# Dilated attention with h resident in SBUF, each weight swept over all its tiles, and a new order in the latent stage

**Trace summary.** One profiled execution on the slowest core, in us unless ns is written; L12 is line 12 of the kernel. 1 busy time (PEld: TensorE's weight loads), 2 busy tenths in 40 slices (PEclk: granted clock), 3 DMA queues, 4 the chain that ended last, 5 costly groups with the idle time before them and its releaser, 6 DMA issues.

```text
span 4711.6 us, 80493 instructions; the slowest of 8 cores (4682.4 to 4711.6 us)
## 1 busy us (share of the span) xinstructions
PE 4378.8 (93%) x29968; PEld 2624.5 (56%) x29968; DVE 1832.0 (39%) x3333; ACT 1547.7 (33%) x2897; POOL 141.6 (3%) x241
## 2 busy tenths in 40 slices
PE   5868999997889797979999999999999999999998
PEld 4756556655555555545555555555555555555554
DVE  3434323331123222234752267224752267323762
ACT  2333566665212122223431144113431144113330
POOL 0000000000000000000000000000000000000000
PEclk8978899998999898989999999999999999999999
DMA  7744699998754535556566655676666755676554
GB/s 191 190 117 110 81 109 107 113 124 126 122 107 108 119 95 113 135 158 198 188 199 216 224 187 188 199 241 195 189 200 210 229 188 188 199 243 199 188 176 167
DMA packets 196768, 781.58 MB, mean 166 GB/s; under 512 B 29300, under 2 KB 50260, under 8 KB 183428
## 3 DMA queue, kind: packets, MB, share of 16 engines
q1 hardware_dynamic: 165876, 581.91, 38.3%
q0 software_dynamic: 30512, 194.53, 25.6%
HBM read 865.53 MB, written 138.96 MB: 213 GB/s over the span
## 4 chain that ended last, share of the span: by engine, by line
PE 84%; DMA 6%; DVE 3%; ACT 2%; SPq 2%; issue 2%; DVEq 0%; POOL 0%; ACTq 0%; POOLq 0%
PE wide L303 78%; PE bank L303 6%; SPq L111 2%; DMA w<-w_dil 2%; ACT sq L312 1%; DMA w<-w_gate_bf 1%; DVE h L318 1%; ACT pt L312 1%; DMA wctx<-w_lat 1%; DMA cs<-cosT 1%; DMA MOs<-os 1%; DMA h<-Hs 0%; DVE tm L318 0%; DMA x<-xT 0%; DVE on L677 0%
## 5 line engine op out<-in xcount | busy, mean ns | idle before, releaser
L303 PE MATMUL wide<-h,w 128*128 128x410 bf16 (+3 forms) x10736 | 1958.9, 341 | 59.7 <-DMA w<-w_dil 44.3
L303 PEld LDWEIGHTS wide<-h,w 128*128 128x128 bf16 x10736 | 1042.5, 98 | 938.9 <-issue 78.3
L303 PE MATMUL wide<-hid,wd 128*128 128x410 bf16 x3440 | 603.1, 336 | 0.7 <-DMA wd<-w_dn_bf 0.7
L318 DVE SCALAR_TENSOR_TENSOR ac<-u,vecs_sb,ac 128x410 f32<-128x410 f32 x860 | 552.5, 643 | 46.6 <-DVE ac L318 2.3
L312 ACT ACTIVATE ac<-u,vecs_sb 128x410 f32<-128x410 f32 x430 | 314.2, 731 | 538.4 <-DVE u L315 538.4
L303 PEld LDWEIGHTS wide<-hid,wd 128*128 128x128 bf16 x3440 | 334.9, 97 | 268.1 <-issue 1.1
L315 DVE TENSOR_TENSOR u<-wide,rs 128x410 f32<-128x410 f32 x430 | 251.3, 584 | 298.0 <-PE wide L303 240.9
L1045 ACT ACTIVATE pt<-wide,vecs_sb 128x1024 bf16<-128x1024 f32 x256 | 284.5, 1113 | 190.0 <-PE wide L303 180.1
L303 PE MATMUL wide<-qn,kh 128*128 128x512 bf16 (+1 forms) x960 | 317.6, 346 | 5.1 <-DVE vh L640 3.2
L303 PE MATMUL wide<-qp,kpe 128*128 128x512 bf16 (+1 forms) x960 | 315.4, 346 | 7.4 <-issue 7.4
L312 ACT ACTIVATE sq<-x 128x410 f32<-128x410 f32 (+1 forms) x166 | 138.4, 834 | 538.6 <-DVE x L315 524.7
(11 more groups left out here) (161 smaller groups left out, 3313.4 us busy)
## 6 DMA issues: line engine op xcount, KB each, us to landing
w<-w_up_bf SPq DMA_DIRECT2D x430, 512.0 KB, 3.8
w<-w_gate_bf SPq DMA_DIRECT2D x160, 512.0 KB, 4.5
wd<-w_dn_bf SPq DMA_DIRECT2D x80, 704.0 KB, 4.7
wd<-w_dn_bf SPq DMA_DIRECT2D x80, 672.0 KB, 4.6
w_up_bf<-w_up POOLq DMA_DIRECT2D x43, 1024.0 KB, 17.4
h<-Hs SPq DMA_DIRECT2D x41, 1024.0 KB, 10.5
w<-w_out_bf SPq DMA_DIRECT2D x80, 512.0 KB, 4.4
x<-xT SPq DMA_DIRECT2D x16, 2048.0 KB, 10.4
```

The costliest lines, as they stand in the source:

```text
L303: P.op("pe", lambda E: E.matmul(out_ap, lhsT=lhsT_ap, rhs=rhs_ap, start=start, stop=stop, **kw), reads=reads, writes=[out_T])
L318: P.op("dve", lambda E: E.scalar_tensor_tensor(out=out_ap, in0=in0, scalar=scalar, in1=in1, op0=op0, op1=op1), reads=reads, writes=[out_T])
```

**Timings so far.**

| what | value |
|---|---|
| time before, three runs | 4713.8, 4869.54, 4890.99 us |
| the profiled execution: time / span of its slowest core (core 6) | 4713.07 us / 4711.6 us |
| spans of the eight cores | 4682.4 to 4711.6 us |
| TensorE busy / VectorE / ScalarE / GpSimd | 93% / 39% / 33% / 3% |
| TensorE in the chain that ended last | 84% |
| granted clock, mean of core 6 | 0.96 |
| latent stage, latent attention, dilated stage, last stage (roughly) | 0 to 440, 440 to 1230, 1230 to 1940, 1940 to 4711 us |
| weight loads of the dilated stage (27 issued in 1150 to 1960 us): issue to landing, least / median / most | 5.5 / 23.0 / 49.9 us |
| wait of the first output projections for their input `mo<-MOs` | 17.2 us |
| one wait of TensorE for the eviction `vt`, in 1190 to 1960 us | 10.8 us |
| DMA share and rate in 600 to 700 us, latent attention | 0.94 and 106 GB/s |

**Computes.**

```python
h = rmsnorm(x, attn_norm_g)                       # x (4, 4096, 2048)
proj = h @ w_in                                   # one projection, cut into:
c_q, c_kv, k_pe, dq, dk, dv, ga, gb = jnp.split(proj, split_at, axis=-1)
gate_a, gate_b = sigmoid(ga + b_a), sigmoid(gb + b_b)
o_a = mla_attention(c_q, c_kv, k_pe, ...) @ w_o_mla        # 8 heads, dense causal
# 12 heads of 128 in 3 groups of 4; (window, dilation) = (128,1), (512,4), (2048,16)
# each query reads itself and the keys d, 2d, ..., window behind it, with ALiBi;
# the groups' outputs of one head slot are combined by their softmax denominators
o_b = dilated_attention(dq, dk, dv) @ w_o_dil              # (B,S,4 slots * 128)
x = x + (gate_a * o_a + gate_b * o_b) @ w_out
h2 = rmsnorm(x, ffn_norm_g)
up, gate = causal_dwconv(h2 @ w_up, conv_w, conv_b)        # 2 * 5504 columns
x = x + (silu(gate) * up) @ w_down
return rmsnorm(x, final_norm_g)
```

**Modification.** In the dilated stage all five tiles of h (`h3[3]` to `h3[7]`) are loaded once and stay in SBUF. The loop goes slot, group (2, 1, 0), kind (k, v, q), tile; each of the 36 weights is used for all its tiles, in a ring of four, and the next one is loaded when one is done, with one cast behind it. Queries have two buffers for all groups, the bias matrices are loaded per slot and group, group 2 now writes the accumulators first, and `halo` is cut in three. In the latent stage x of tile j+2 is loaded and squared at the start of tile j's turn, ahead of the projections, and only its row sums (`stage_ss`) stay in the middle; tile 7's first four context projections move into tile 6's turn, so that the query weights are loaded a turn earlier. Of the casts, 56 in place of 66 are issued in the latent attention, and the last ones in the first FFN. In the last stage the tiles change places in SBUF.

```diff
@@ -380,37 +380,40 @@
     VN0 = (15, 12, 0)
     s3z = Space(3, 143200, 180064)
     w3 = [s3z("w3_0", [128, 16, 128], BF16)]
-    hr3 = Ring([s3z("h3_%d" % i, [128, 16, 512], BF16) for i in range(2)])
+    h3 = {j: s3z("h3_%d" % j, [128, 16, 512], BF16) for j in (3, 4)}
     s3a = Space(3, 3072, 44064)
-    w3 += [s3a("w3_%d" % i, [128, 16, 128], BF16) for i in range(1, 9)]
-    Uacc = s3a("uacc", [128, NEXT], F32)
+    for j in (5, 6):
+        h3[j] = s3a("h3_%d" % j, [128, 16, 512], BF16)
+    Zacc = s3a("zacc", [128, NEXT], F32)
     s3b = Space(3, 44064, 102016)
-    kT2 = [s3b("dk2_%d" % i, [128, NOWN], BF16) for i in range(2)]
+    h3[7] = s3b("h3_7", [128, 16, 512], BF16)
+    w3 += [s3b("w3_%d" % i, [128, 16, 128], BF16) for i in range(1, 4)]
+    wr3 = Ring(w3)
+    kT2 = s3b("dk2", [128, NOWN], BF16)
     vT2 = s3b("dv2", [128, NOWN], BF16)
     vt2 = s3b("vt2", [128, 16, 128], BF16)
-    kT = [[s3b("dk%d" % g, [128, SEQ - KBASE[g]], BF16)] for g in range(2)] + [kT2]
-    Vt = [s3b("vt0", [128, 17, 128], BF16), s3b("vt1", [128, 20, 128], BF16), vt2]
+    qbuf = [s3b("dqa", [128, NEXT], BF16)]
+    kT = [s3b("dk%d" % g, [128, SEQ - KBASE[g]], BF16) for g in range(2)] + [kT2]
+    hb = s3b("hb", [2, 12, 2], F32)
     Vtail = [s3b("vtail%d" % i, [2, 128], BF16) for i in range(3)]
-    qT = [s3b("dq%d" % g, [128, NEXT], BF16) for g in range(3)]
-    s3b.at = 92640
-    w3 += [s3b("w3_%d" % i, [128, 16, 128], BF16) for i in range(9, 11)]
...
@@ -541,22 +542,22 @@
         LOOK1 = 2
         staged = []
 
-        def stage(j):
+        for j in range(2):
             staged.append(stage_x(j))
             stage_ss(*staged[-1])
-        stage(0)
-        stage(1)
         older, prev, units = [], None, []
         for j in range(NT1):
+            more = j + 2 < NT1
+            if more:
+                staged.append(stage_x(j + 2))
             _, xt, sq, ht, cs = staged.pop(0)
             rope, kv, q, ctx, tails = stage_l(j, ht, cs)
-            more = j + 2 < NT1
             if j == 0:
                 rope()
                 kv()
                 first = ctx
                 older = tails
-                stage(2)
+                stage_ss(*staged[-1])
                 continue
             rope()
             for f in older:
@@ -570,19 +571,27 @@
                         for f in tails:
                             f()
                         del tails[:]
-                stage(3)
+                stage_ss(*staged[-1])
             elif j < 8:
+                if j == 6:
+                    ctx7 = stage_l(7, staged[0][3], None)[3]
                 for i in range(4):
-                    ctx(i)
-                if more:
-                    stage(j + 2)
+                    if j < 7:
+                        ctx(i)
+                    if j == 6:
+                        ctx7(i)
+                if j == 6:
+                    for i in range(4):
+                        wl_load(i)
+                if j == 7:
+                    kv()
+                stage_ss(*staged[-1])
                 for i in range(4, 8):
                     ctx(i)
-                kv()
+                if j < 7:
+                    kv()
                 cast_some(cast_i[0] + 1, P.ops[-1])
                 if j == 7:
-                    for i in range(4):
-                        wl_load(i)
                     prev = q
                     late = tails
             else:
@@ -598,7 +607,7 @@
                 if j < 12:
                     vctx_batch(2 * (j - 8))
                 if more:
-                    stage(j + 2)
+                    stage_ss(*staged[-1])
                 if j < 12:
                     vctx_batch(2 * (j - 8) + 1)
                 q()
...
-            P.dma("sp", bm.t[:], bm_d.rearrange("p (h w c) -> p h w c", h=12, w=2), writes=[bm], key="bm")
-            P.dma("sp", hb.t[:], hb_d.rearrange("p (h c) -> p h c", h=12), writes=[hb], key="hb")
-
-        def load_w(s, kind, g):
-            w = wr3.next()
-            P.dma("pool", w.t[:], w_dil_d[kind * 12 + g * 4 + s].rearrange("p (k m) -> p k m", m=128), writes=[w],
-                  key="w3_%d" % (wcnt[0] % 11))
-            wcnt[0] += 1
-            return w
+        WSEQ = [(s, k, g) for s in range(4) for g in (2, 1, 0) for k in (1, 2, 0)]
+        wq = []
+
+        def load_w():
+            if wcnt[0] < len(WSEQ):
+                s, kind, g = WSEQ[wcnt[0]]
+                w = wr3.next()
+                P.dma("pool", w.t[:], w_dil_d[kind * 12 + g * 4 + s].rearrange("p (k m) -> p k m", m=128), writes=[w],
+                      key="w3_%d" % (wcnt[0] % 4))
+                wcnt[0] += 1
+                wq.append(w)
 
         def load_h(j):
-            ht = hr3.next()
-            key = "h3_%d" % ((hr3.i - 1) % 2)
             for a in range(2):
-                P.dma("sp", ht.t[:, :, a * 256:a * 256 + 256], Hs[2 * j + a], reads=[Hs_M], writes=[ht], key=key, par=True)
-            return ht
+                P.dma("sp", h3[j].t[:, :, a * 256:a * 256 + 256], Hs[2 * j + a], reads=[Hs_M], writes=[h3[j]], key="h3_%d" % j, par=True)
+
+        def load_bias(s, g):
+            P.dma("sp", bm[g].t[:], bm_d.rearrange("p (h w c) -> p h w c", h=12, w=2)[:, g * 4 + s], writes=[bm[g]], key="bm%d" % g)
+
+        def qsel(s, g):
+            i = (3 * s + 2 - g) % 2
+            return qbuf[i], qbj[i]
 
...
+                    if g == 2:
                         P.op("dve", lambda E, v=v, i_ap=i_ap: E.tensor_copy(out=v, in_=i_ap), reads=[src_T], writes=[acc])
                     else:
                         tt(acc, v, i_ap, v, ALU.add, [src_T, acc])
             return a_step, b_step
...
         def stage3():
-            wt = wt0
             for s in range(4):
-                nwt = {}
-                for j in range(3, 8):
-                    ht = hts.pop(0)
-                    need = WORDER[0:7] if j == 3 else WORDER
-                    if j == 4 and s < 3:
-                        for kg in WORDER[0:2]:
-                            nwt[kg] = load_w(s + 1, *kg)
-                    if j == 4:
-                        push(halo(s))
-                    for kg in need:
-                        chunk(s, j, kg[0], kg[1], wt[kg], ht)
-                        if j == 3 and kg[1] == 1 and kg[0] > 0:
-                            edge(kg[0], wt[kg])
-                        work[0] += 1.0 if j > 3 or kg[1] == 1 and kg[0] > 0 else 0.2
-                        if work[0] >= 0.9:
-                            run_steps()
-                            work[0] = 0
-                        yield
-                    idx = s * 5 + j - 3 + 2
-                    if idx < 20:
-                        hts.append(load_h(3 + idx % 5))
-                    if j >= 4:
-                        cast_some(cast_i[0] + 2, P.ops[-1])
-                        push(quad(s, 0, j))
-                        push(quad(s, 1, j))
-                if s < 3:
-                    for kg in WORDER[2:]:
-                        nwt[kg] = load_w(s + 1, *kg)
-                    wt = nwt
-                else:
-                    cast_some(len(casts), P.ops[-1])
-                steps.append(lambda: v2_transposes(0))
-                steps.append(lambda: v2_transposes(1))
-                for j in range(4, 8):
-                    push(quad(s, 2, j))
+                for g in (2, 1, 0):
+                    for kind in (1, 2, 0):
+                        w = wq.pop(0)
+                        tiles = range(4, 8) if g == 2 and kind > 0 else range(3, 8)
+                        if g == 1 and kind > 0:
+                            edge(kind, w)
+                        for j in tiles:
+                            chunk(s, j, kind, g, w, h3[j])
+                            work[0] += 1.0 if j > 3 or g == 1 and kind > 0 else 0.2
+                            if kind == 0:
+                                push(halo(s, g) if j == 3 else quad(s, g, j) if g < 2 else None)
+                            if work[0] >= 0.9:
+                                run_steps()
+                                work[0] = 0
+                            yield
+                        load_w()
+                        cast_some(cast_i[0] + 1, P.ops[-1])
+                        if g == 2 and kind == 2:
+                            steps.append(lambda: v2_transposes(0))
+                            steps.append(lambda: v2_transposes(1))
+                    if g == 2:
+                        for j in range(4, 8):
+                            push(quad(s, 2, j))
+                    if s < 3:
+                        steps.append(lambda s=s, g=g: load_bias(s + 1, g))
                 steps.append(lambda s=s: finish3(s))
 
         gen3 = stage3()
@@ -995,20 +1001,21 @@
             u()
         pend, LAG = [], 2
         gsteps = [0]
-        ncast_p1, ncast_p2 = cast_i[0], 66
+        ncast_p1, ncast_p2 = cast_i[0], 56
         for h in range(8):
             Kh, Vh, qn, qp = cur
             first = 0
             if h < 7:
```

(109 more changed lines are left out.)

4 lines of the change are left out of this document (removed).

**Predicted.** The prediction took TensorE, 93% busy, to bound the kernel. Its terms summed to 85 + 15 + 60 + 20 = 180 us from 4713, less a little for new waits, giving 4550 us, between 4460 and 4660.

**Outcome.** New time over old: 0.9542, so faster.

The changed kernel takes 4498.38 us (median of four runs, 4492.64 to 4503.08); its time over that of the kernel before is 0.9542 (95% interval 0.9519 to 0.9565), 4.6% less.

The account below looks back on a forecast made before the run.

Parts of the forecast that it names:

- the 17 us taken off for new waits: Whole kernel: a little taken off the 180 us sum for new waits on the fewer buffers, 17 us.
- that term: Latent stage: shorter waits for the square and query weights, 60 us, and a higher clock, 20 us.
- 60 us of waits: Latent stage: of 114 us waiting for square and query weights, 70 us outside the start should mostly go, 60 us.
- 20 us of clock: Latent stage: the clock, 0.52 to 0.86 in two stretches with waits, gives back 20 us.
- The dilated term: Dilated stage: 85 us from weight waits with their clock, and 15 us from the wait for the attention output.
- 85 us for weights with their clock: Dilated stage, mostly slot changes: weights serving five tiles, loaded three ahead, remove nearly all 69 us waits and 25 us clock loss.
- 15 us for the end: End of dilated stage: slot 3 ends with one attention step, so gates cover the 17.2 us attention-output wait; 15 us.
- The feared rival: Dilated stage: weight plus cast need 20 us against 17, 36 weights wait 3 us; about 4690 us; within 2% had 0.22.

**Why the prediction was right, and where it was short.**

The prediction said 4550 us, between 4460 and 4660, and gave 0.75 to faster by over 2%. Measured were 4498 us and a ratio of 0.954. The direction was right, and so were the two stages that shrink; the sum was 52 us short. In the medians of the eight cores, the latent stage gave 76.5 us where 80 were forecast and the dilated stage 132.3 where 100 were forecast; the 17 us taken off for new waits weren't lost, the attention gave 6.5 us, and the last stage took 5.3 us more.

**The main cause is the order of work in GpSimd's queue at the changes of head slot in the dilated stage.** It is the largest part that was measured by itself, though not clearly larger than the latent stage's. In the kernel before, seven weight loads stood behind two casts, and the casts waited for a reload of h that could start only after the slot's last chunk. TensorE waited 69 us in all for weights, nearly all of it there, and ran at its lower clock behind each gap. With those loads put ahead of the casts as the one change (the casts then wait for the last of the loads), a slot took 168.9 us in place of 198.0 (167.5 in the changed kernel), and the kernel got 69 us faster (95% interval 51 to 87), against about 215 us for the whole change. The Trainium skill, page "DMA: Bandwidth & Descriptors", section "Anatomy of one DMA — SWDGE (gpsimd) path", says that a DMA's semaphore wait happens on the issuing sequencer before dispatch; the traces agree: GpSimd stood idle for 33.3 us ahead of the casts, the loads went out at 1388.9 us, right after them, and with the new order one by one from 1325 us.

**The second cause is the latent stage, and that term was right in its sum.** Forecast were 60 us of waits and 20 us of clock. On core 6 the stage ended 78.1 us earlier: 50.8 us of idle time (125.1 to 74.3) and 27.3 us of busy time (356.3 to 329.0), at a mean clock of 0.86 and then 0.95. That part alone made the kernel 65 us faster (95% interval 46 to 84). Squares of x are made half a tile earlier, so only the three waits at the very start stay (42.2 us), and the query weights' wait of 28.0 us is gone. A new wait, for `kpe`, took back 12 us.

**The dilated term was mis-sized.** The prediction had 85 us for weights with their clock and 15 us for the end, 100 in all; the stage got 139.1 us shorter on core 6 and 132.3 in the median. The first part held: the new order alone took 82.5 us off the stage in the median (91.6 on core 6). What was too small is the rest, 49.8 us in the median. On core 6, where it is 47.5 us (734.7 to 687.2), the rows of the stage with the new order alone and then of the changed kernel are (stretch, length, TensorE busy, then weight loads, VectorE, ScalarE, GpSimd, granted clock, DMA share, GB/s):

```profile
1197.70:1932.40 734.70, 690.11 (x5689) 430.12 (x5761) 207.00 (x326) 167.82 (x263) 38.67 (x71) 0.98 0.56 124
1132.10:1819.30 687.20, 672.46 (x5802) 425.12 (x5860) 200.61 (x326) 161.37 (x260) 43.97 (x79) 1.00 0.48 89
```

Of it, 29.9 us are idle time (44.6 to 14.7). With the new order alone TensorE still waited 16.4 us for the attention output (not at all in the changed kernel), 15.9 us for exponentials (now 5.0) and 3.7 us for an eviction at the start:

```profile
PE wide L303 <- DMA mo<-MOs: 16.4, 1, 16.4
PE wide L303 <- ACT pt L312: 15.9, 14, 4.2
```

The other 17.6 us are busy time of nearly the same work, at a mean clock of 0.98 and then 1.00. The prediction priced the wait at the end and not the clock around it, nor the waits for exponentials: in the kernel before, TensorE was busy for 47 of the last 71 us of the stage at a clock of 0.80. The Trainium skill, page "TensorE: Matmul & The Clock Gate", Part 1, has the engine at 1.2 GHz when idle and 2.4 GHz when busy; the traces agree, with a stretch at 0.50, the lower level, in a gap and 1.00 elsewhere.

**Why it said loops and residency, and what they do.** The prediction said that seven weights are asked for at once, which was so, but not why so late, and it ascribed the cure to weights that serve five tiles and are loaded three ahead. The runs showed that the turn isn't needed for the gaps: with h still reloaded, 30 MB in three slots, a slot was 1.3 us longer than in the changed kernel. The new loop is another way to the same end: without reloads there is none for a cast to wait for, and each load goes out ahead of its cast. The two small edits together, order of the loads and latent part, gave about 138 us of the 215. Of the remaining third, no run tells how much the turned loops or the resident h give.

**What it subtracted for new waits did not come.** Some 17 us were taken off for fewer buffers; all waits of TensorE in the dilated stage are now about 11 us. The feared rival, a software DMA queue that can't deliver a weight and a cast in the 17 us of their matmuls, did not come either: a weight lands after 5.7 us in the median, and no wait for one is left.

**A cost it did not see is paid by fewer casts.** The new kernel issues ten loads of h during the attention in place of six. With 66 casts there the attention took 765.8 us on core 6, with 56 it takes 728.8; on core 4 the difference is 34 us, and the whole kernel took 4528 us in place of 4498. So the smaller number of casts is no gain against the kernel before (736.7 us), but without it some 30 us would be given back. That it is the loads of h that make the casts dear is argued from the counts, and no run shows it.

**The last stage did not quite stay.** The prediction left it as it was; its median grew by 5.3 us, and with it TensorE's wait for gate weights, from 4.9 to 10.3 us. Some casts are now issued in this stage; no run shows whether they are the reason.

Left open: how the last 47.5 us of the dilated stage (core 6) divide between the turned loops and their group order, the resident h, the bias loads and the three-part halo. Bias matrices loaded in parts cut TensorE's wait at the start from 12.2 to 5.7 us in the median of the cores, and the stage by 2.4 us.

**What to carry to other kernels.**

When a load arrives late, look at what the issuing engine did just before it: a DMA that waits holds up all those behind it, and moving the load ahead of it may be worth as much as a new loop order. A gap can cost more than its own length: with the order of the loads alone, TensorE's idle time in the stage fell by 70.8 us on core 6 and its busy time by another 20.8 us. So price each gap with the busy time at a reduced clock around it. Compare all cores of both traces and not one: the slowest of before, core 6, made the gain in the dilated stage seem 7 us larger and hid a small loss in the last stage. Before a prefetch is made larger, count what else the DMA engines must do in that stretch.

**What was not expected of the hardware.**

**Large loads hold up small stores on SyncE.** Near the end of the attention, SyncE issues eight loads of h in the changed kernel, and the attention's small output stores stand behind them. Three rows of core 1: SyncE, VectorE, TensorE:

```profile
983.54 91.08 SPq L111 DMA_DIRECT2D h<-Hs  x8
1074.73 34.10 SPq L111 DMA_DIRECT2D MOs<-os  x5
```

```profile
1091.58 0.42 DVE L694 COPY os<-tbank 128x512 bf16<-128x512 bf16 x1 [54.49 <-DMA MOs<-os]
```

```profile
1092.74 2.72 PE L303 MATMUL bank<-h,w 128*128 128x512 bf16 x6 [31.61 <-DVE pt L315]
```

Issuing the eight loads took 91 us, one of them up to 32.6 us. The first of the stores behind them was ready at 1007.9 us and went out at 1074.7, 67 us late; VectorE waited 54.5 us for a free buffer, and TensorE 31.6 us for VectorE. The kernel before has a like wait of 22.8 us behind three such loads, so this is the largest single wait left between start and end, and no part of the gain. The Trainium skill, page "Perfetto Trace Analysis", section "DMA Optimizations", says that it may make sense to give inputs one issuing engine and outputs another; no run here tried it.

**DMA share alone says little.** With 1 MB copies beside the changed kernel's work, one slot of core 6 ran unharmed at a share of 0.87 (167.4 us), and the next, at 0.76, took 13 us more, 8 of them in pauses that no semaphore explains. Other cores lost up to 11 us in the first of these slots, so what decides it is open.
